# Pool adds up six squares in four more norms, and one block's final sum moves behind the convolution stage

## The chip, the cores and the metric

The kernel runs on the eight cores of one Trainium2 chip. Every core runs the same program on one prompt sequence of 2048 rows and 16 sample rows. The metric is the time of the slowest core in microseconds (us); lower is better. A core has TensorE (PE, matrix products), VectorE (DVE), ScalarE (ACT), GpSimd (Pool) and SyncE (SP). Each works off its own list of instructions in order, and they wait for one another with semaphores. Matmuls write to PSUM, eight banks of 512 fp32 columns; everything else lies in SBUF.

## The reference

One decoder layer in fp32, and a final norm:

```python
h = rmsnorm(r, g_mix);  proj = h @ w_in                  # u | B | C | h
y_pool = pooled means (windows 2, 4, 8, 16) @ w_pool;  y_conv = bg * causal_dwconv(cg * hv)
r = r + concat(y_pool, y_conv) @ w_out
h2 = rmsnorm(r, g_ffn);  up = causal_dwconv(h2 @ w_up);  a, v = split(up)
r = r + (silu(a) * v) @ w_down
r = r + sigmoid(rmsnorm(r, g_ple) @ w_ple_gate) * (p @ w_ple_proj)
y = rmsnorm(r, g_final)
# rmsnorm(x, g) = x * rsqrt(mean(x * x) + 1e-6) * g, the mean over 1024 channels
```

So each row of r is normed four times: "mix", "ffn", "ple" and "fin". Outputs are y and the last rows of the states.

## The kernel before

Channels lie on partitions (8 slices `k` of 128), rows along the free axis. The 2064 rows are cut into five blocks of 416, 416, 416, 408 and 408 columns. Tile 0 (t = 0) holds blocks 0 to 2, tile 1 holds blocks 3 and 4. For each tile the stages run in the order u_stage, conv_stage, out_stage (output projection, "po"), then up and down projections in three parts, where the last down projection ("pd") has a stage of its own, and gate_stage. The same 102 units of weights are streamed for each tile into a ring of ten slots; Pool issues these transfers (`weights(n)`, L1347), and an issue waits until PE is done with the unit ten before.

A norm works so. ScalarE squares slice k (L847) as soon as DVE has added it up (L1185). PE multiplies squares with a 128 x 128 matrix of ones (L643, `ones`), which sums over the partitions into one "stat" bank. ScalarE closes it with logarithm and exponential (L852, L866), and DVE applies root and gain to each slice (L1059), which gives the right-hand side H of the next stage. What `ones` multiplies is given by `terms` as a list. In a plain norm Pool first adds squares in pairs (L1404, `pairs_stage`), and each pair and each single square gets a ones-matmul. In a `chained` norm Pool makes three pairs and adds them up too (L1409), so that one matmul stands for six squares, and three are left: squares 6 and 7, and the chain. Before, the "ffn" and "ple" norms are chained in blocks 0, 1 and 3, where the next block's projection gives PE work until the sum is wanted. In blocks 2 and 4, the last of their tiles, "ffn" has three pairs and two singles (5 matmuls) and "ple" two pairs and four singles (6 matmuls). There PE issues the first two behind the projection's groups 6 and 7, and the others behind the first matmul group of the next stage (`mid` in up_stage, `bi == 0 and oc == 0` in gate_stage), since that group still uses the earlier H.

In the last block of a tile `pairs_stage` also issues one weight unit after every slice. In tile 0's "ple" stage it carries sums for block 4's "mix" norm as well (`fold`, L1360).

The final norm of block 2 is summed by `fold` too: four adds on Pool over GB, (0,2), (1,3), (4,1), (0,4), and one ones-matmul, which PE issues in block 4's output projection, after the stat of ("ffn", 3). Before, these adds stand in Pool's conv_stage of tile 1 ahead of j = 1. There DVE applies the final norm of block 0 (L1059, R<-R,VEC,RS), makes products of PSUM and SBUF (L1151), taps (L1158, and L1165 for the 16 sample columns) and pooling sums (L1074 to L1106). PE's L679 are the small pool projections, four of which for block 4 stand between the groups of block 3's output projection.

Of the kernel before, what the change touches and what calls it, by code (L numbers as in the profile page):

```python
# [18 lines left out]
LASTB = 4  # L19
# [75 lines left out]
def conv_subs(t, j):  # L95
    return SINGLES[t] if t == 1 and j == 3 else SUBS[t]
# [35 lines left out]
def last_adds(kind, b):  # L132

    return ((0, 2), (4, 5), (1, 3)) if (kind, b) == ("mix", 4) else ((0, 4),)
# [5 lines left out]
def sums_len(g):  # L140
    return 2 + g


def chained(kind, b):

    return kind in ("ffn", "ple") and b not in (2, LASTB)


def norm_plan():

    out = {}
    for b in range(NBLK):
        last = b in (2, 4)
        out["mix", b] = (0, {0: (1, 3, 5, 7), 1: (5, 7)}.get(b, ()))
        out["ffn", b] = (3, ())
        out["ple", b] = (2 if last else 3, ())
        out["fin", b] = (0 if b == LASTB else 3, ())
    return out


NORMS = norm_plan()


# [240 lines left out]
def build_pass(found):  # L404
# [41 lines left out]
    with es:  # L446
# [69 lines left out]
        def row(S, g, a, z, bi=0, nb=1):  # L516
            if S == (2,):
                return U2[:, g:g + 1, 16 + a:16 + z]
            return SCR[:, homes.scr["row", S, g], bi:bi + nb, 16 + a:16 + z]

        def sq_at(kind, b, k):

            if (kind, b) in FOLDED:
                return place_at(kind, b, PLACE[k])
            if kind == "fin":
                o = GSLOT[b] * BW
                return GB[:, GSQ[k], o:o + BN[b]]
            return h_at(b, k)

        def place_at(kind, b, p):  # L530

            if (kind, b) == ("mix", 3):
                o = p // 2 * BW
                return GB[:, 6 + p % 2, o:o + BN[b]]
            o = (0 if kind == "mix" else GSLOT[b]) * BW
            return GB[:, GPLACE[p], o:o + BN[b]]
# [14 lines left out]
        def terms(kind, b):  # L551

            if (kind, b) in FOLDED:
                return [("sum", add) for add in last_adds(kind, b)]
            pairs = NORMS[kind, b][0]
            if chained(kind, b):
                return [("sq", 6), ("sq", 7), ("pair", 0)]
            out = [("pair", m) for m in range(pairs)] + [("sq", k) for k in range(2 * pairs, 8)]
            if kind == "fin" and pairs:
                out[2], out[3] = out[3], out[2]  # L560
            return out
# [771 lines left out]
        def pool_program(e):  # L1333
# [3 lines left out]
            def weights(n):  # L1337

                for _ in range(n):
                    i = sent[0]  # L1340
                    if i == NUNIT * len(TILES):
                        return
                    if i >= NW:
                        w.wait_ge(pe_done, PE("unit", i - NW))
                    u, slot = i % NUNIT, i % NW
                    cols = unit_cols[u] * 128
                    e.dma_start(out=WS[:, slot, 0:cols], in_=wst_d[u, :, 0:cols]).then_inc(w_landed[slot], 16)  # L1347
                    sent[0] += 1

            def fold(kind, b, *adds):  # L1350

                for p, q in adds:
                    if (p, q) in ADD_SQ:
                        w.wait_ge(act_done, ACT("sq", kind, b, ADD_SQ[p, q]))
                    for before in ADD_AFTER.get((p, q), ()):
                        if kind == "fin" and before in DVE_ADDS:
                            w.wait_ge(dve_done, DVE("pair", kind, b, DVE_ADDS.index(before)))
                        else:
                            w.wait_ge(pool_done, POOL("add", kind, b, *before))
                    e.tensor_tensor(out=place_at(kind, b, p), in0=place_at(kind, b, p), in1=place_at(kind, b, q),  # L1360
                                    op=ALU.add).then_inc(pool_done, POOL.tick("add", kind, b, p, q))

            def conv_stage(t):
                sums = iter([g for g in range(4) for _ in range(sums_len(g))] if t else [])
                left = {g: sums_len(g) for g in range(4)}
                skip = [9]

                def some(n):
                    for _ in range(n):
                        if skip[0]:  # L1370
                            skip[0] -= 1
                            continue
                        g = next(sums, None)
                        if g is None:
                            return
                        left[g] -= 1
                        if left[g] == 0:
                            S = (LASTB,)
                            w.wait_ge(act_done, ACT("u", LASTB, g))
                            e.tensor_copy(out=UOUT[:, g, :], in_=row(S, g, NPR_LAST - 15, BN[LASTB])[:, 0, :]  # L1380
                                          ).then_inc(pool_done, POOL.tick("uout", g))
                for j in range(4):
                    if t == 1 and j == 1:
                        fold("fin", 2, (0, 2), (1, 3), (4, 1), (0, 4))
                    for S in conv_subs(t, j):
                        nf = FILL_LAST if t == 1 and j == 3 else FILL[t]
                        some(nf[0])
                        if LASTB in S:
                            o = 16 + NPR_LAST
                            w.wait_ge(dve_done, DVE("hv", j, S))  # L1390
                            e.tensor_copy(out=COUT[:, j, :],
                                          in_=SCR[:, homes.scr["cg", j, S], S.index(LASTB), o - 2:16 + BN[LASTB]]
                                          ).then_inc(pool_done, POOL.tick("cout", j))
                        some(nf[1] + nf[2])
                    weights(3)

            def pairs_stage(t, kind):
                blks = TILES[t]
                for bi, b in enumerate(blks):
                    for oc in range(8):  # L1400
                        if oc % 2 and oc // 2 < NORMS[kind, b][0]:
                            m = oc // 2
                            w.wait_ge(act_done, ACT("sq", kind, b, oc))
                            e.tensor_tensor(out=sq_at(kind, b, 2 * m), in0=sq_at(kind, b, 2 * m),  # L1404
                                            in1=sq_at(kind, b, 2 * m + 1),
                                            op=ALU.add).then_inc(pool_done, POOL.tick("pair", kind, b, m))
                            if m and chained(kind, b):
                                w.wait_ge(pool_done, POOL("pair", kind, b, m))
                                e.tensor_tensor(out=sq_at(kind, b, 0), in0=sq_at(kind, b, 0),  # L1409
                                                in1=sq_at(kind, b, 2 * m),  # L1410
                                                op=ALU.add).then_inc(pool_done, POOL.tick("chain", kind, b, m))
                        if t == 0 and kind == "ple":
                            fold("mix", 4, *{(1, 5): ((0, 1),), (2, 0): ((2, 3), (0, 2)),
                                             (2, 3): ((4, 5), (1, 3))}.get((bi, oc), ()))
                        if bi == len(blks) - 1:
                            weights(1)
                    if kind == "ple":
                        o = GSLOT[b] * BW
                        w.wait_ge(pe_done, PE("pd", b, 7))
                        e.dma_start(out=GB[:, 4:6, o:o + BW], in_=pT[b]).then_inc(p_landed[b], 16)  # L1420
# [260 lines left out]
```

## Time and profile before

| | |
|---|---|
| median of 3 runs | 819.93 us (819.39 to 820.9) |
| the profiled execution | 819.52 us, span of its slowest core (core 2) 817.9 us |
| spans of all cores | 816.6 to 817.9 us, mean granted clock 0.992 to 0.995 |
| PE matmul busy | 790.4 us, 97% |
| DVE, ACT, Pool busy | 559.2, 352.4, 336.7 us |
| a weight unit, issue to landing | 6.0 us |

Times of single instructions are from the span's start. The granted clock is given as a share of 2.4 GHz, so 0.50 is 1.2 GHz. In rows of the timeline "x3" merges three instructions, and the bracket gives the engine's idle time ahead and what ended it. Matmuls overlap, so a row's length is a bit more than the time to the next. PEld is the weight load that runs ahead of a matmul, and its start is the better mark of when PE goes on.

### The profile page before, as it was taken

What the parts mean: (1) busy time and instruction counts of PE and PEld (TensorE: products, weight loads), DVE (VectorE), ACT (ScalarE), POOL (GpSimd) and SP (SyncE); (2) the same over time, 40 slices, a digit from 0 to 9 for tenths busy, and PEclk for the clock granted to TensorE, in tenths of its full rate; (3) what the DMA queues carried; (4) which work ended last, traced back from release to release, by engine and by line L of the source; (5) the groups of instructions that cost most, each with busy time, mean ns of one, the idle gap of its engine ahead of it and who ended that gap; (6) DMA issues with size and microseconds to landing.
All of it is one profiled execution on the core that took longest, in us unless ns stands there. A gap on an engine that the chain in (4) does not pass through costs nothing.

```text
span 817.9 us, 12655 instructions; the slowest of 8 cores (816.6 to 817.9 us)
## 1 busy us (share of the span) xinstructions
PE 790.4 (97%) x4112; PEld 768.9 (94%) x4112; DVE 559.2 (68%) x821; ACT 352.4 (43%) x580; POOL 336.7 (41%) x425
## 2 busy tenths in 40 slices
PE   4899999999999999999999999999999999999994
PEld 3799999999999999999999999999999999999993
DVE  3477746877655775577755768886797876677456
ACT  2523334555202552455546554316552142355564
POOL 2110126254412446244448674425255155255552
PEclk9999999999999999999999999999999999999997
DMA  9864453355482436344365429695488976757534
GB/s 263 262 149 111 104 141 94 113 165 132 117 231 68 119 79 165 93 127 131 104 157 131 118 55 274 192 252 136 137 216 220 296 187 174 205 164 212 164 97 167
DMA packets 36063, 129.29 MB, mean 158 GB/s; under 512 B 4224, under 2 KB 6912, under 8 KB 35232
## 3 DMA queue, kind: packets, MB, share of 16 engines
q0 software_dynamic: 30928, 107.38, 49.3%
q1 hardware_dynamic: 5072, 21.10, 8.4%
q8 instruction: 35, 0.57, 0.3%
q14 instruction: 28, 0.23, 0.1%
HBM read 119.44 MB, written 9.88 MB: 158 GB/s over the span
## 4 chain that ended last, share of the span: by engine, by line
PE 86%; DVE 8%; issue 2%; ACT 1%; DMA 1%; DVEq 0%; SPq 0%; ACTq 0%
PE PS L614 66%; PE PS L600 16%; DVE SCR L1213 4%; PE PS L643 2%; PE PS L775 2%; DMA R<-xT 1%; DVE R L1059 1%; DVE SCR L1158 1%; DVE H L1059 1%; PE PS L679 0%; DVE GB L1172 0%; DVE SCR L1151 0%; DVE SCR L1083 0%; ACT PS L852 0%; DVE SCR L1074 0%
## 5 line engine op out<-in xcount | busy, mean ns | idle before, releaser
L614 PE MATMUL PS<-H,WS 128*128 128x418 f32 (+3 forms) x2560 | 494.4, 351 | 0.2
L614 PEld LDWEIGHTS PS<-H,WS 128*128 128x128 f32 x2560 | 477.8, 188 | 7.5 <-issue 1.6
L1213 DVE SCALAR_TENSOR_TENSOR SCR<-PS,VEC,SCR 128x832 f32<-128x832 f32 (+3 forms) x288 | 247.2, 872 | 73.9 <-ACT SCR L949 57.6
L1428 POOL TENSOR_TENSOR GB<-SCR 128x832 fp32r<-128x832 f32 (+3 forms) x72 | 112.3, 1560 | 200.8 <-DVE SCR L1213 123.7
L1347 POOL DMA_DIRECT2D WS<-wst x204 | 112.4, 555 | 169.3 <-PE PS L614 101.8
L949 ACT ACTIVATE SCR<-PS,VEC 128x832 f32<-128x832 f32 (+3 forms) x144 | 125.1, 875 | 114.7 <-PE PS L614 114.5
L614 PE MATMUL PS<-GB,WS 128*128 128x416 f32 (+1 forms) x712 | 137.5, 350 | 0.1
L614 PEld LDWEIGHTS PS<-GB,WS 128*128 128x128 f32 x712 | 132.8, 188 | 1.0 <-issue 0.3
L600 PE MATMUL PS<-GB,WS 128*128 128x416 f32 (+1 forms) x488 | 95.7, 350 | 1.1 <-DVE SCR L1213 0.6
L600 PEld LDWEIGHTS PS<-GB,WS 128*128 128x128 f32 x488 | 90.7, 188 | 2.8 <-issue 2.3
L1059 DVE SCALAR_TENSOR_TENSOR H<-R,VEC,PS 128x416 fp32r<-128x416 f32 (+1 forms) x104 | 61.4, 639 | 43.1 <-ACT PS L866 43.1
L847 ACT ACTIVATE H<-R 128x416 fp32r<-128x416 f32 (+1 forms) x98 | 50.7, 548 | 55.9 <-DVE R L1185 49.2
L954 ACT ACTIVATE SCR<-SCR 128x832 f32<-128x832 f32 (+3 forms) x72 | 52.4, 728 | 46.2 <-DVE SCR L1213 30.6
L1269 DVE TENSOR_TENSOR R<-PS,R 128x832 f32<-128x832 f32 (+2 forms) x48 | 41.1, 872 | 42.7 <-PE PS L614 30.3
L1443 POOL TENSOR_TENSOR R<-SCR,R 128x416 f32<-128x416 f32 (+1 forms) x39 | 45.2, 1163 | 30.9 <-DVE SCR L1296 29.7
L1185 DVE TENSOR_TENSOR R<-PS,R 128x416 f32<-128x416 f32 (+1 forms) x80 | 43.5, 582 | 18.5 <-PE PS L614 11.3
L1296 DVE SCALAR_TENSOR_TENSOR SCR<-SCR,PS 128x416 f32<-128x416 f32 (+1 forms) x40 | 23.1, 580 | 32.9 <-ACT SCR L986 17.8
L1404 POOL TENSOR_TENSOR H<-H 128x416 fp32r<-128x416 f32 (+1 forms) x28 | 30.1, 1079 | 36.6 <-ACT H L847 35.4
L600 PE MATMUL PS<-H,WS 128*128 128x432 f32 (+1 forms) x160 | 36.9, 387 | 4.3 <-DVE H L1059 4.3
L947 ACT ACTIVATE FOUT<-PS 128x18 f32<-128x18 f32 x44 | 8.0, 182 | 76.1 <-PE PS L614 76.1
L600 PEld LDWEIGHTS PS<-H,WS 128*128 128x128 f32 x160 | 32.0, 205 | 8.5 <-issue 7.0
L847 ACT ACTIVATE GB<-R 128x408 fp32r<-128x408 f32 (+1 forms) x48 | 25.6, 546 | 29.7 <-POOL R L1443 27.1
(77 smaller groups left out, 403.4 us busy)
## 6 DMA issues: line engine op xcount, KB each, us to landing
WS<-wst POOLq DMA_DIRECT2D x188, 512.0 KB, 6.0
yT<-R SPq DMA_DIRECT2D x4, 1664.0 KB, 9.9
WS<-wst POOLq DMA_DIRECT2D x16, 384.0 KB, 4.2
R<-xT SPq DMA_DIRECT2D x2, 1664.0 KB, 10.7
R<-xT SPq DMA_DIRECT2D x6, 416.0 KB, 7.8
R<-xT SPq DMA_DIRECT2D x3, 832.0 KB, 11.0
GB<-pT POOLq DMA_DIRECT2D x5, 416.0 KB, 4.9
SCR<-xT SPq DMA_DIRECT2D x1, 1664.0 KB, 13.3
```

Source lines behind the costliest of these rows:

```text
L600: ins = e.matmul(PS[:, homes.bank[name] + bi, 0:BN[c] + halo], lhs[:, k, :], rhs(c, k), start=i == 0, stop=i == nk - 1)
L614: ins = e.matmul(PS[:, homes.bank[name] + bi, 0:BN[c] + halo], lhs[:, k, :], rhs(c, k), start=k == 0, stop=k == nk - 1)
L847: e.activation(out=sq_at(kind, b, k), in_=norm_in(kind, b, k), func=AF.Square).then_inc(act_done, ACT.tick("sq", kind, b, k))
L949: e.activation(out=scr(A, S), in_=psv(bk, S, 2, n + 2), func=AF.Identity, scale=vcol(FW + 88 + c), bias=vcol(FB + c)).then_inc(act_done, A ...
L954: e.activation(out=scr(A, S), in_=scr(A, S), func=AF.Silu).then_inc(act_done, ACT.tick("silu", j, S))
L1059: e.scalar_tensor_tensor(out=r_at(b, k) if kind == "fin" else h_at(b, k), in0=norm_in(kind, b, k), scalar=vcol(gain + k), in1=root_at(kind ...
L1185: e.tensor_tensor(out=r_at(b, oc), in0=PS[:, homes.bank[name], 0:BN[b]], in1=r_at(b, oc), op=ALU.add).then_inc(dve_done, DVE.tick(*name))
L1213: e.scalar_tensor_tensor(out=scr(A, S), in0=psv(bk, S, 2 - d, n + 2 - d), scalar=vcol(FW + 44 * (2 - d) + c), in1=scr(A, S), op0=ALU.mult, ...
L1269: e.tensor_tensor(out=r_wide(S, oc), in0=psv(bk, S), in1=r_wide(S, oc), op=ALU.add).then_inc(dve_done, DVE.tick("dn", pi, oc, S))
L1347: e.dma_start(out=WS[:, slot, 0:cols], in_=wst_d[u, :, 0:cols]).then_inc(w_landed[slot], 16)
L1428: e.tensor_tensor(out=g_wide(S, j - PARTS[pi][0]), in0=scr(A, S), in1=scr(V, S), op=ALU.mult).then_inc(pool_done, POOL.tick("g", j, S))
L1443: e.tensor_tensor(out=r_at(b, oc), in0=SCR[:, homes.scr["gt", b, oc], 0, 16:16 + BN[b]], in1=r_at(b, oc), op=ALU.add).then_inc(pool_done, ...
```

## The change

All four "ffn" and "ple" norms of blocks 2 and 4 become chained: Pool makes three pairs and two chain sums, PE three ones-matmuls, all of them behind the first group of the next stage. For these blocks the chain is taken first, and squares 6 and 7 after it. The fold of ("fin", 2) moves from the convolution stage of tile 1 to the start of block 3's part of `pairs_stage`, so that it runs beside block 3's output projection.

```diff
 def chained(kind, b):
-    return kind in ("ffn", "ple") and b not in (2, LASTB)
+    return kind in ("ffn", "ple")
@@ norm_plan
-        last = b in (2, 4)
-        out["ple", b] = (2 if last else 3, ())
+        out["ple", b] = (3, ())
@@ terms
             if chained(kind, b):
-                return [("sq", 6), ("sq", 7), ("pair", 0)]
+                singles = [("sq", 6), ("sq", 7)]
+                return [("pair", 0)] + singles if b in (2, LASTB) else singles + [("pair", 0)]
@@ pool_program, conv_stage
                 for j in range(4):
-                    if t == 1 and j == 1:
-                        fold("fin", 2, (0, 2), (1, 3), (4, 1), (0, 4))
@@ pool_program, pairs_stage
                 for bi, b in enumerate(blks):
+                    if (kind, b) == ("ffn", 3):
+                        fold("fin", 2, (0, 2), (1, 3), (4, 1), (0, 4))
```

PE at the entry to tile 0's gate: ones-matmuls over H are for norm ("ple", 2), those over GB for ("mix", 4), L775 is the first projection of the embedding. Before:

```order
L614 MATMUL PS<-GB,WS 128x416 x7
L643 MATMUL PS<-H,ONES 128x416 [waits pool_done]
L614 MATMUL PS<-GB,WS 128x416 [waits dve_done]
L614 MATMUL PS<-GB,WS 128x416 x7
L643 MATMUL PS<-H,ONES 128x416 [waits pool_done]
L614 MATMUL PS<-H,WS 128x416 [waits w_landed2,dve_done]
L614 MATMUL PS<-H,WS 128x416 x7
L643 MATMUL PS<-H,ONES 128x416 [waits act_done] x4
L643 MATMUL PS<-GB,ONES 128x408
L643 MATMUL PS<-GB,ONES 128x408 [waits pool_done] x2
L775 MATMUL PS<-GB,WS 128x416 [waits w_landed4,dve_done]
```

And now:

```order
L614 MATMUL PS<-GB,WS 128x416 x7
L614 MATMUL PS<-H,WS 128x416 [waits w_landed2,dve_done]
L614 MATMUL PS<-H,WS 128x416 x7
L643 MATMUL PS<-H,ONES 128x416 [waits pool_done]
L643 MATMUL PS<-H,ONES 128x416 [waits act_done] x2
L643 MATMUL PS<-GB,ONES 128x408 x3
L775 MATMUL PS<-GB,WS 128x416 [waits w_landed4,dve_done]
```

The two ones-matmuls between the projection's groups are gone, and of the four behind the gate's first group three are left, of which the first waits for Pool.

Pool at the same place: L1404 are pairs, L1409 chain sums, L1360 the sums for block 4's "mix" norm. Before:

```order
L1347 DMA WS<-wst 128x1024 [waits pe_done] x2
L1404 TENSOR_TENSOR H<-H 128x416 [waits act_done]
L1360 TENSOR_TENSOR GB<-GB 128x408
L1360 TENSOR_TENSOR GB<-GB 128x408 [waits act_done]
L1347 DMA WS<-wst 128x1024 [waits pe_done] x5
```

And now:

```order
L1347 DMA WS<-wst 128x1024 [waits pe_done] x2
L1404 TENSOR_TENSOR H<-H 128x416 [waits act_done]
L1409 TENSOR_TENSOR H<-H 128x416 [waits pool_done]
L1360 TENSOR_TENSOR GB<-GB 128x408
L1360 TENSOR_TENSOR GB<-GB 128x408 [waits act_done]
L1347 DMA WS<-wst 128x1024 [waits pe_done] x2
L1404 TENSOR_TENSOR H<-H 128x416 [waits act_done]
L1409 TENSOR_TENSOR H<-H 128x416 [waits pool_done]
L1347 DMA WS<-wst 128x1024 [waits pe_done] x3
```

The second pair is followed by a chain sum, and a third pair and the last chain sum stand in the middle of the weight issues.

Pool from the end of tile 1's convolution stage on, now (before, the four L1360 stood further ahead, behind the first COUT copy and its three weight issues):

```order
L1389 COPY COUT<-SCR 128x18 [waits dve_done]
L1347 DMA WS<-wst 128x1024 [waits pe_done] x3
L1476 CAST H<-HSF 128x8x2
L1360 TENSOR_TENSOR GB<-GB 128x416 x2
L1360 TENSOR_TENSOR GB<-GB 128x416 [waits pool_done] x2
L1404 TENSOR_TENSOR H<-H 128x408 [waits act_done] x2
L1409 TENSOR_TENSOR H<-H 128x408 [waits pool_done]
```

The four adds are now ahead of block 3's pairs.

## Rows read from the trace of the kernel before

**Rows 1.** The page, part 4: shares of the chain that ended last.

```profile
PE 86%; DVE 8%; issue 2%; ACT 1%; DMA 1%; DVEq 0%; SPq 0%; ACTq 0%
```

**Rows 2.** Timeline of core 2: start, length, engine, line, what; entry to tile 0's up-projection.

```profile
137.95 1.09 POOL L1404 TENSOR_TENSOR H<-H 128x416 fp32r<-128x416 f32 x1 [0.54 <-PE PS L614]
...
138.87 2.06 ACT L847 ACTIVATE H<-R 128x416 fp32r<-128x416 f32 x4 [1.06 <-DVE R L1185]
138.99 1.10 POOL L1347 DMA_DIRECT2D WS<-wst  x2
...
139.61 1.68 PE L614 MATMUL PS<-H,WS 128*128 128x418 f32 x8
140.10 1.11 POOL L1404 TENSOR_TENSOR H<-H 128x416 fp32r<-128x416 f32 x1
...
141.32 0.49 PEld L643 LDWEIGHTS PS<-H,ONES 128*128 128x128 f32 x3 [0.38 <-issue]
```

**Rows 3.** Timeline, entry to tile 0's gate stage.

```profile
443.60 2.09 POOL L1360 TENSOR_TENSOR GB<-GB 128x408 fp32r<-128x408 f32 x2
...
445.58 0.84 PEld L643 LDWEIGHTS PS<-H,ONES 128*128 128x128 f32 x4
445.64 2.70 POOL L1347 DMA_DIRECT2D WS<-wst  x5
...
446.34 0.56 PEld L643 LDWEIGHTS PS<-GB,ONES 128*128 128x128 f32 x3
```

**Rows 4.** Timeline, entries to tile 1's up-projection and gate stage.

```profile
571.34 1.09 POOL L1404 TENSOR_TENSOR H<-H 128x408 fp32r<-128x408 f32 x1
...
770.38 2.70 POOL L1347 DMA_DIRECT2D WS<-wst  x5
...
772.30 0.87 PEld L643 LDWEIGHTS PS<-H,ONES 128*128 128x128 f32 x4
```

**Rows 5.** The chain in order of time (start, length, what), where it turns.

```profile
575.29 3.93 DVE H L1059 x7
...
621.71 8.26 PE PS L600 x43
```

**Rows 6.** Timeline of tile 1's convolution stage, and two lines' min/median/max (ns).

```profile
512.56 0.54 PE L679 MATMUL PS<-GB,WP 128*128 128x408 f32 x2
...
513.12 1.01 DVE L1151 TENSOR_TENSOR SCR<-PS,SCR 128x820 f32<-128x820 f32 x1 [2.79 <-PE PS L679]
...
517.18 5.44 POOL L1360 TENSOR_TENSOR GB<-GB 128x416 fp32r<-128x416 f32 x4
...
519.65 4.56 DVE L1059 SCALAR_TENSOR_TENSOR R<-R,VEC,RS 128x416 f32<-128x416 f32 x5
...
521.90 0.35 PE L679 MATMUL PS<-GB,WP 128*128 128x408 f32 x1
...
L1165 DVE SCALAR_TENSOR_TENSOR SCR<-SCR,VEC,CBASE x4: 236/236/871, 517.7 to 551.1; 128x16 f32<-128x16 f32 x4
...
L1059 DVE SCALAR_TENSOR_TENSOR R<-R,VEC,RS x24: 640/646/1478, 514.0 to 647.8; 128x416 f32<-128x416 f32 x24
```

**Rows 7.** Timeline, block 3's output projection in tile 1.

```profile
551.32 0.22 POOL L1476 CAST H<-HSF 128x16 fp32r<-128x16 f32 x1
...
552.62 0.42 PE L679 MATMUL PS<-GB,WP 128*128 128x408 f32 x1 [1.05 <-DVE R L1185]
...
553.75 2.10 POOL L1404 TENSOR_TENSOR H<-H 128x408 fp32r<-128x408 f32 x2 [2.21 <-ACT H L847]
...
555.99 1.07 POOL L1409 TENSOR_TENSOR H<-H 128x408 fp32r<-128x408 f32 x1
...
560.80 0.56 PEld L643 LDWEIGHTS PS<-H,ONES 128*128 128x128 f32 x3
```

**Rows 8.** Tile 0's start: core 2's timeline, then windows (length, PE busy, clock) of cores 2, 0.

```profile
27.89 4.85 PE L600 MATMUL PS<-H,WS 128*128 128x432 f32 x16 [2.17 <-DVE H L1059]
...
24.00:33.00 9.00, 6.83 (x27) 0.81 0.73 234
...
24.00:33.00 9.00, 6.18 (x32) 1.00 0.74 210
```

## The prediction

> **What bounds the kernel now.** I read the chain of waits first: 86% of the span lies on TensorE (PE) and 8% on VectorE (DVE) [rows 1]. So PE is the engine to follow: what makes it wait is paid in full unless a later wait takes it up. Then I read the order of time at the five places that the diff touches, on PE, on Pool and on the engines between.
>
> At the entry to the up-projection of tile 0 PE runs the first matmul group over H (139.61, 8 matmuls, about 1.5 us) and then has a small idle piece before it loads for the ones-matmuls of norm ("ffn", 2) at 141.32. ScalarE's last square ended at 138.87 + 2.06 = 140.93, and Pool's third pair sum at 140.10 + 1.11 = 141.21. So PE already waits for Pool there, by 0.11 us of signal time [rows 2]. Pool has no free time before it: pair at 137.95, two weight DMA issues at 138.99, pair at 140.10. At the entry to the gate of tile 0 the first four ones-matmuls of ("ple", 2) begin at 445.58, behind squares alone [rows 3]. The same two patterns stand in tile 1, behind the pair at 571.34 and the issues at 770.38 [rows 4]. From 575 to 622 the chain lies on DVE and ScalarE and then returns to PE [rows 5], so a later norm there moves DVE as well as PE.
>
> **Four norms: what goes, what comes.** Per ffn norm two ones-matmuls go (5 to 3), per ple norm three (6 to 3): ten in all, each about 0.19 us apart (three load in 0.56) [rows 7], so 1.9 us of PE work. That is the gain meant, and it is a bound from below: it counts only if PE does not wait afterwards. It does. The first of the three that are left now needs Pool's second chain sum, and Pool adds in order. A chain sum costs 0.14 of gap plus 1.07, so 1.21 us (the two pairs end at 553.75 + 2.10 = 555.85, the chain sum runs 555.99 to 557.06) [rows 7].
>
> First place, norm ("ffn", 2). Before the release Pool now does pair, chain, two weight issues, pair, chain. That is 2 x 1.21 = 2.42 us more than before, and its squares are ready in time, so nothing shortens it. PE, DVE and ScalarE all stand behind it: **+2.4 us**. The two matmuls taken out ahead only make PE arrive 0.38 earlier and wait longer: it has about 140.75 behind it and goes on at 143.75, a stop of 3.0 us. Bounds: +2.0 (if Pool's sums overlap more) to +2.6.
>
> Second place, norm ("ple", 2). Before, only two pairs were asked of Pool here, and none late. Now, from the end of pair 1 at about 443.63 [rows 3]: chain 1.21 (444.84), two sums of block 4's norm 2.09 (446.93), two weight issues 2 x 0.54 (448.0), pair 1.08 (449.1), chain 1.21 (450.3), signal 0.11 (450.4). Then three ones-matmuls 0.56 (450.96), where the loads on GB now start; before they started at 446.34. **+4.6 us**; PE stands still from about 445.3 to 450.4, 5.1 us. Bounds +4.0 to +5.0. ScalarE's closing of the norm, its table load and the first tanh come later by the same, so the gate stage keeps its own pattern.
>
> Third place, norm ("ffn", 4): the pattern of the first, with the same two extra sums. PE and DVE are late alike, and the chain there [rows 5] has no slack between them: **+2.4 us**, bounds +2.0 to +2.6.
>
> Fourth place, norm ("ple", 4) [rows 4]. Pair 1 ends at about 770.42; chain 1.21 (771.63), two issues 1.08 (772.7), pair 1.06 (773.8), chain 1.21 (774.97), signal 0.11, three ones-matmuls 0.56: 775.64. Before, the fourth ended at 772.30 + 0.87 = 773.17. **+2.5 us**, bounds +2.0 to +2.8. Of the weight units, three per place are issued 2.4 us later (4.6 at the second). They are sent ten units ahead of use and land some 6 us after issue, while the six units before them take PE over 9 us: no charge.
>
> **The moved sum of ("fin", 2).** Pool's four adds ran at 517.18 for 5.44 us, 1.36 each. Beside them DVE's five applies that read two SBUF tensors took 4.56 us, and the 16-column tap took 0.871 against 0.236 for its three sisters [rows 6]. Two such applies alone take 1.21 (median 0.646 each, longest 1.478), so five should take about 3.0. DVE thus lost 1.6 + 0.6 = 2.2 us. Is DVE on the path? Its next product starts where the applies end, 524.1, though the matmuls it reads were over at 521.90. At the first such place the product begins 0.56 after PE's next line (513.12 against 512.56) [rows 6]; so it could start at 522.46, and the gain stops at 524.12 - 522.46 = 1.66 us. From there DVE works almost without idle to 551, and PE stops for it at 552.62 (1.05 us) and shorter before and behind [rows 7], about 2 us in all. So **-1.7 us**, bounds -2.2 and 0.
>
> This pair of engines is where a page bears on the case. The rows show that both lose: Pool about 0.3 us an add, DVE 2.2 in all. The Trainium skill, page "SBUF — State Buffer", section "Who interferes with whom", says that a VectorE instruction with two SBUF inputs and a GpSimd instruction that reads SBUF exclude one another for the whole instruction. By that, and by the rows' busy times alone, the stretch of both is their sum, 4.3 + 3.2 = 7.5 us, where the trace has 517.18 to 524.21, 7.0; it agrees, and at the new place, where DVE adds a PSUM operand, it would charge nothing.
>
> The four adds now stand behind the HSF copy, ahead of block 3's pairs. The copy ends at 551.54, or 549.9 with the 1.7 taken off. Four adds of 1.07 and two gaps of 0.14: 554.4. Block 3's pairs, chains and last chain took 553.75 to 559.3, 5.55 us, so they now end at 559.95, and PE may load at 560.06. PE's third ones-load would be at 561.17 - 1.66 = 559.51 [rows 7]. So **+0.55 us** is given back, bounds 0 and +1.2. Block 2's own sum is needed later than that and is hidden.
>
> **What the stops do to the clock.** After a stop of 2.17 us (PE had run ones-matmuls before it) PE restarted at 27.89 at the full 2.4 GHz and then fell: 9 us hold a mean grant of 0.81, which is 3.4 us at 1.2 GHz. Core 0 had the same stop and kept 1.00 [rows 8]. Of the other six, three fell as core 2 did and three kept it. The new stops, three of 3.0 us and one of 5.1, are all longer, so I expect falls at most of them on most cores, and the time is that of the slowest. A fall of 3.4 us costs at most 1.7 where PE alone sets the pace, and nothing where DVE does. I take 0.7 each, below the middle, because in the third and fourth place PE has DVE or ScalarE beside it: **+2.8 us**, bounds 0 and +6.8.
>
> The Trainium skill, "TensorE: Matmul & The Clock Gate", section "What's actually happening", says that 1.2 GHz is the resting state and 2.4 GHz is granted for activity. By it a stall costs more than its length; the fall after 27.89 agrees, and core 0 shows that not every stall does.
>
> **The sum.** 2.4 + 4.6 + 2.4 + 2.5 = 11.9; less 1.7, plus 0.55: 10.8; with the clock 13.6. The profiled execution took 819.52 (span 817.9), 0.4 below the median of the runs, 819.93. So 819.5 + 13.6 + 0.4, about **833.6 us**.
>
> **Rivals.** (1) The stops come as worked out, but the clock holds: 819.9 + 10.8 = 830.7. For it: core 0 at 24 to 33. Against: the new stops are longer. (2) The clock falls everywhere at full price and the moved sum brings nothing: 819.9 + 11.9 + 0.55 + 6.8 = 839. Against: it needs every bound at its end on one core. (3) The other side: the chain sums are hidden. If Pool's last chain sum were done before ScalarE's last square, nothing would wait, PE would keep its 1.9 us, and the moved sum 1.1: 819.9 - 3.0 = 816.9, faster. It decides at the release: Pool must be ready by 140.93 at the first place, but its three sums and two issues already run to 141.21 there without the chains. For it only that the weight issues' spans on Pool may be partly not real. (4) The second place is hidden by the gate stage, which has waits of its own on DVE, so that only about 7 remain of 11.9: 819.9 + 6 = 826. Against: ScalarE and DVE start that stage from the same release.
>
> **How the numbers follow.** The forecast, 829.5 to 838: 0.70, the clock rival (830.7) lies in that range and holds 0.25 of it. Rival 4 and other partial cover, 822 to 829: 0.15. Rival 2, above 838: 0.09. Rival 3: 0.03; that they cancel within the measurement: 0.03. To leave no more than 0.2 out, the range is 828.5 to 838.5. A measurement of this kernel can tell about 0.2%, 1.6 us, from no change: faster 0.03, same 0.03, slower 0.94.
>
> **What would show it.** In the trace after: PE idle before the ones-matmuls at four places, released by Pool's chain sum, of about 3, 5, 3 and 3 us; the loads on GB after the second at about 453.4; a grant of 0.5 for some 3 us behind them. In the convolution stage of tile 1 the five applies in about 3.0 us, and no 1 us stop before the second late pool projection. At block 4's first ones-matmuls some 0.5 us of waiting for Pool. Wrong it would be if PE's wait were released by ScalarE's squares, if the gate stage ended at its old time, or if the grant stayed at 1.00.

## The result, and the profile after

The changed kernel took 848.36 us (median of 6 runs: five of 847.3 to 849.2, one of 885.1), against 819.78 before (6 runs, 819.4 to 820.9). The ratio is 1.034 [1.033, 1.035]: slower by 28.6 us. The prediction said 833.6 and at most 838.5. The direction is right and the size is not. The profiled execution took 847.36.

The spans and mean granted clocks of all cores, in the profiled run after:

```profile
core 0: 845.2 us, clock 0.949
core 1: 842.9 us, clock 0.953
core 2: 835.4 us, clock 0.975
core 3: 835.0 us, clock 0.975
core 4: 833.7 us, clock 0.983
core 5: 832.4 us, clock 0.983
core 6: 844.9 us, clock 0.953
core 7: 845.8 us, clock 0.949
```

Before, the eight cores lay within 1.3 us of one another. Now they fall into three kinds, and the kinds go by neighbouring pairs. Cores 4 and 5 grew by 15.6 and 16.7 us, 2 to 3 us more than the forecast of 13.6. Cores 2 and 3 grew by 17.5, and cores 0, 1, 6 and 7 by 26 to 29. So there are two questions: is the sum right on a core like 4, and what do the others pay besides?

The page of core 7, parts 1 and 4 (part 4 answers to [rows 1]), and the clock line of part 2:

```profile
PE 809.5 (96%) x4102; PEld 792.1 (94%) x4102; DVE 557.4 (66%) x821; ACT 354.5 (42%) x580; POOL 345.2 (41%) x435
...
PEclk9999998999999999999998888888889999999998
...
PE 91%; DVE 3%; POOL 2%; issue 1%; ACT 1%; DMA 1%; SPq 0%; DVEq 0%; POOLq 0%; ACTq 0%
```

PE is busy for 19 us more than on core 2 before (790.4), although it has ten matmuls fewer. Nine slices in the middle of the clock line say 8, and those are where its matmuls got longer. Pool now holds 2% of the chain.

What PE waited for, core 7 (total us, times, longest):

```profile
PE PS L643 <- POOL H L1409: 11.9, 4, 4.9
```

Four waits for Pool's last chain sum, 11.9 us. **The stops are there, at the four places named, and released by what was named.** The same four on core 4, which answer to [rows 2], [rows 3] and [rows 4] (start, length, what, idle ahead and its releaser):

```profile
143.79 1.38 PE L643 MATMUL PS<-H,ONES 128*128 128x416 f32 x3 [2.84 <-POOL H L1409]
...
455.19 1.38 PE L643 MATMUL PS<-H,ONES 128*128 128x416 f32 x3 [4.88 <-POOL H L1409]
...
585.47 0.79 PE L643 MATMUL PS<-H,ONES 128*128 128x408 f32 x3 [2.64 <-POOL H L1409]
...
788.21 1.36 PE L643 MATMUL PS<-H,ONES 128*128 128x408 f32 x3 [2.81 <-POOL H L1409]
```

2.84, 4.88, 2.64 and 2.81, where the forecast was 3, 5, 3 and 3. Pool on core 7 at the second place shows the five steps of the sum in their order:

```profile
446.58 1.08 POOL L1404 TENSOR_TENSOR H<-H 128x416 fp32r<-128x416 f32 x1
447.81 1.09 POOL L1409 TENSOR_TENSOR H<-H 128x416 fp32r<-128x416 f32 x1
...
448.86 2.06 POOL L1360 TENSOR_TENSOR GB<-GB 128x408 fp32r<-128x408 f32 x2
450.87 1.10 POOL L1347 DMA_DIRECT2D WS<-wst  x2
451.98 1.08 POOL L1404 TENSOR_TENSOR H<-H 128x416 fp32r<-128x416 f32 x1
453.20 1.06 POOL L1409 TENSOR_TENSOR H<-H 128x416 fp32r<-128x416 f32 x1
```

**Behind a stop the clock falls**, as forecast: in this profile to 0.50 on seven cores at the first stop, on all eight at the second and the fourth, and on four at the third, where the other four ran at 0.81. The ones-matmuls of the first place on core 4, then on core 0 (min/median/max ns):

```profile
L643 PE MATMUL PS<-H,ONES x3: 548/548/683, 143.8 to 144.6; 128*128 128x416 f32 x3
```

```profile
L643 PE MATMUL PS<-H,ONES x3: 350/353/429, 143.3 to 143.8; 128*128 128x416 f32 x3
```

Core 4 is at 1.2 GHz already when it goes on, core 0 still at 2.4. So the three ones-matmuls at the restart took 1.38 us on core 4 and 0.81 on core 0: some 0.5 us more, a thing that the sum of the stop had not counted.

**And then the level that was not forecast.** Windows of core 7 around the second stop (length; busy us and count of PE, PEld, DVE, ACT, Pool; granted clock; DMA share; GB/s):

```profile
454.00:456.00 2.00, 1.60 (x5) 1.57 (x6) 0.00 (x0) 0.12 (x1) 2.00 (x5) 0.50 1.23 348
456.00:458.00 2.00, 2.00 (x8) 1.92 (x7) 0.00 (x0) 1.82 (x4) 0.51 (x1) 0.50 0.78 193
...
460.00:462.00 2.00, 2.00 (x13) 1.98 (x12) 1.18 (x2) 0.54 (x2) 1.06 (x2) 1.00 1.00 291
462.00:464.00 2.00, 2.00 (x12) 2.00 (x11) 0.76 (x2) 1.51 (x3) 1.09 (x3) 0.87 0.81 262
464.00:466.00 2.00, 2.00 (x11) 2.00 (x11) 1.65 (x4) 1.07 (x2) 1.59 (x2) 0.81 0.03 8
...
464.00:624.00 160.00, 158.63 (x750) 158.27 (x750) 110.65 (x186) 69.77 (x129) 71.03 (x92) 0.81 0.48 143
...
626.00:646.00 20.00, 20.00 (x109) 19.89 (x108) 16.96 (x23) 10.51 (x18) 10.80 (x10) 1.00 0.63 206
```

The fall to 0.50 ends before 460, the grant is 1.00 for some 3 us, and then it is 0.81 for 160 us without a break, with PE busy for 158.6 us of it. After that it is 1.00 again under the same load. The same 160 us on core 4:

```profile
464.00:624.00 160.00, 155.48 (x817) 153.32 (x817) 122.87 (x199) 75.50 (x140) 76.91 (x97) 0.99 0.54 160
```

750 matmuls against 817: 67 fewer, and at 0.19 us each that is 12.7 us of work left over. The closings of the norms (ScalarE, L852) say the same. Against the profile before, core 7 was 10.5 us late and core 4 10.8 at the closing of ("ple", 2); at that of ("ffn", 4) it was 24.6 and 13.8. Call it a spell: 0.81 for some 160 us on a pair of cores. Cores 0, 1, 6 and 7 had it from 463, cores 2 and 3 from about 796 to the end, cores 4 and 5 not at all.

So on a core without a spell the change cost some 16 us, and a spell about 12 more. Of the six runs only this one was profiled; where the spells of the others began is not on record. The 0.81 in [rows 8] is another matter: that is the mean of a window with 3.4 us at 0.50 in it.

### The profile page after: what moved, and what is told of

It is laid out like the page before. It is cut to its first block, busy times and chain, and to the rows that moved or that the text cites. A ratio compares the mean times of both kernels' runs of the same rounds, so it can differ in the third digit from the quotient of the medians.

```text
span 845.8 us, 12642 instructions; the slowest of 8 cores (832.4 to 845.8 us)
## 1 busy us (share of the span) xinstructions
PE 809.5 (96%) x4102; PEld 792.1 (94%) x4102; DVE 557.4 (66%) x821; ACT 354.5 (42%) x580; POOL 345.2 (41%) x435
## 4 chain that ended last, share of the span: by engine, by line
PE 91%; DVE 3%; POOL 2%; issue 1%; ACT 1%; DMA 1%; SPq 0%; DVEq 0%; POOLq 0%; ACTq 0%
PE PS L614 71%; PE PS L600 15%; PE PS L643 2%; PE PS L775 2%; DVE H L1059 1%; DVE R L1185 1%; POOL H L1404 1%; DMA R<-xT 1%; POOL H L1409 1%; PE PS L679 0%; DVE R L1059 0%; POOL WS L1347 0%; ACT H L847 0%; ACT PS L852 0%; ACT PS L866 0%
## 5 line engine op out<-in xcount | busy, mean ns | idle before, releaser
L614 PE MATMUL PS<-H,WS 128*128 128x418 f32 (+3 forms) x2560 | 510.2, 359 | 0.0
L614 PEld LDWEIGHTS PS<-H,WS 128*128 128x128 f32 x2560 | 495.6, 196 | 5.4 <-issue 0.2
L614 PEld LDWEIGHTS PS<-GB,WS 128*128 128x128 f32 x712 | 134.4, 191 | 0.7
L600 PEld LDWEIGHTS PS<-GB,WS 128*128 128x128 f32 x488 | 92.4, 192 | 1.2 <-issue 0.6
L1185 DVE TENSOR_TENSOR R<-PS,R 128x416 f32<-128x416 f32 (+1 forms) x80 | 43.5, 580 | 20.7 <-PE PS L614 13.6
L1404 POOL TENSOR_TENSOR H<-H 128x416 fp32r<-128x416 f32 (+1 forms) x30 | 32.1, 1073 | 34.9 <-ACT H L847 34.7
L600 PEld LDWEIGHTS PS<-H,WS 128*128 128x128 f32 x160 | 33.1, 212 | 8.1 <-issue 7.2
L643 PE MATMUL PS<-H,ONES 128*128 128x416 f32 (+1 forms) x54 | 17.8, 434 | 20.7 <-POOL H L1409 11.9
## 6 DMA issues: line engine op xcount, KB each, us to landing
R<-xT SPq DMA_DIRECT2D x2, 1664.0 KB, 10.5
R<-xT SPq DMA_DIRECT2D x3, 832.0 KB, 10.8
```

Source lines behind the costliest of these rows:

```text
L600: ins = e.matmul(PS[:, homes.bank[name] + bi, 0:BN[c] + halo], lhs[:, k, :], rhs(c, k), start=i == 0, stop=i == nk - 1)
L614: ins = e.matmul(PS[:, homes.bank[name] + bi, 0:BN[c] + halo], lhs[:, k, :], rhs(c, k), start=k == 0, stop=k == nk - 1)
L1185: e.tensor_tensor(out=r_at(b, oc), in0=PS[:, homes.bank[name], 0:BN[b]], in1=r_at(b, oc), op=ALU.add).then_inc(dve_done, DVE.tick(*name))
```

## The experiments

The experiments ran on two other chips. Spells were common there, in the kernel before as well. Whole runs there fall into those with a spell and those without, so each kernel is compared by its undisturbed cores, in all of its runs: a core with a mean grant over 0.97, and its own span. The figures are medians over these cores, with their number in brackets; single ones spread by 1 to 3 us around them. The kernel before has 817.1 on the first chip (the profiled run), 818.1 (52) on the second, and 817.5 (34) and 817.7 (94) on the third. Most of the expectations are in times of whole runs, which lie some 2 us above these spans (819.8 on the first chip), so what is compared below is the difference to the kernel before.

### One half of the change at a time

Only the fold moved (e1_fold):

```diff
@@ conv_stage
-                    if t == 1 and j == 1:
-                        fold("fin", 2, (0, 2), (1, 3), (4, 1), (0, 4))
@@ pairs_stage
+                    if (kind, b) == ("ffn", 3):
+                        fold("fin", 2, (0, 2), (1, 3), (4, 1), (0, 4))
```

> The kernel before with the moved sum of ('fin', 2) alone. Forecast as it was made: 1.66 us from the convolution stage less 0.55 for block 3's pairs, so 818.8 us. Theory from the trace after: the same 1.66 us is won and given back, because the 16-column tap of block 4 (three SBUF operands) meets the moved adds and takes 2.27 us instead of 0.24; then the time is 819.8 to 820.3 and PE stands still about 1.8 us ahead of the second late pool projection. No granted clock below 1.00 between 40 and 800 us by either.

Measured: undisturbed cores 818.3 (26), before 818.1. No gain and no loss, where 1.1 us less was forecast; the second theory holds. The trace says why. Core 0 at the new place:

```profile
548.83 2.27 DVE L1165 SCALAR_TENSOR_TENSOR SCR<-SCR,VEC,CBASE 128x16 f32<-128x16 f32 x1
...
548.94 4.54 POOL L1360 TENSOR_TENSOR GB<-GB 128x416 fp32r<-128x416 f32 x4
...
552.42 0.43 PE L679 MATMUL PS<-GB,WP 128*128 128x408 f32 x1 [1.82 <-DVE R L1185]
```

DVE's last tap on the 16 sample columns reads three SBUF tensors. Before it took 0.24 us there; now it takes 2.27, held up beside Pool's first two adds. DVE's additions of block 3's residual stand behind it, and PE stops for them at the second late pool projection for 1.82 us, where it had stopped for 1.05 [rows 7]. The gain of the convolution stage came as forecast (here too the five applies took 2.89 us instead of 4.56), and it was lost again here. One of the eight cores (core 5) fell to 0.50 behind this stop, which neither theory had.

Only the four norms (e2_norms): the changed kernel with the fold back in its old place:

```diff
@@ conv_stage
+                    if t == 1 and j == 1:
+                        fold("fin", 2, (0, 2), (1, 3), (4, 1), (0, 4))
@@ pairs_stage
-                    if (kind, b) == ("ffn", 3):
-                        fold("fin", 2, (0, 2), (1, 3), (4, 1), (0, 4))
```

> The change without the moved sum: four norms chained, the adds of ('fin', 2) where they were. If all of the loss comes from the norms: 848 us, within 1 us of the changed kernel, with a granted clock of 0.81 for some 160 us on several cores. If the moved sum has a part in it: 820 plus 16 (the cores that kept their clock), near 836.

Measured: 832.8 (20 cores), so +14.7. The norms are the whole loss of an undisturbed core, and the fold adds nothing either way. Three of the four whole runs took 848.4 to 848.9, as the first theory has it, but not for its reason: in the profiled one the spell began at 34 us, ahead of the first chained norm. The run without a spell took 835.45.

### One norm at a time

Norm ("ple", 2) alone (e3_ple2), and norm ("ffn", 2) alone (e5_ffn2), each from the kernel before. The excerpt shows the first; the number of pairs and the order of the terms are changed to match, and e5_ffn2 names its own norm:

```diff
-    return kind in ("ffn", "ple") and b not in (2, LASTB)
+    return kind in ("ffn", "ple") and (b not in (2, LASTB) or (kind, b) in (('ple', 2),))
```

> The kernel before with the norm ('ple', 2) alone chained: one stop of PE of 5 us. Theory that one stop with its restart is enough for the granted clock of 0.81: 819.8 + 5.0 + 0.5 + 12.5, so 838. Rival that it takes the history of several stops: 825.3, clock back at 1.00 within 10 us of the restart on all cores.

> The kernel before with the norm ('ffn', 2) alone chained: one stop of PE of 3.0 us at 141. On cores that never show a granted clock of 0.81 the later stages are 2.4 us late from the stop and 1.8 to 2.4 us more from matmuls at 1.2 GHz behind it, together 4.9 as in the changed kernel, so 825. Rival that the restart is free, as the prediction's 0.7 says: 823.

Measured: 823.7 (34 cores, before 818.1): +5.6. And 821.3 (28 cores, before 817.5): +3.8, between the 4.9 of the theory and the 3 or so of its rival. All six whole runs of e3_ple2 had a spell (841.2 to 842.5), but in its profile it began at 34 us on cores 6 and 7, ahead of the stop, and the clock of the other six was back at 1.00 within 10 us of the restart: that one stop brings a spell is not shown. The two places of tile 1 are left with 14.7 - 5.6 - 3.8 = 5.3. Against forecast stops of 4.6, 2.4 and, for the two together, 4.9, these are 1.0, 1.4 and 0.4 us more.

### The stops filled

PE runs useless ones-matmuls into the norm's bank while it waits; the first real one then starts the bank anew. Nothing else changes (e4_fill):

```diff
@@ ones(kind, b), first term
+                        if kind in ("ffn", "ple") and b in (2, LASTB):
+                            first = 0 if b == 2 else 3
+                            for _ in range({('ffn', 2): 15, ('ple', 2): 25, ('ffn', 4): 14, ('ple', 4): 14}[kind, b]):
+                                e.matmul(stat_at(kind, b), ONES[:, :], h_at(first, 0), start=True, stop=True)
```

> The changed kernel, and PE runs 15, 25, 14 and 14 matmuls of no use into the stat bank ahead of the ones-matmuls of the four norms, so that it waits as long but is not idle. Theory that the idle PE brings the clock down and the restart brings 0.81: no granted clock under 1.00 from 40 to 800 us, and the time is the stops alone, 819.8 + 2.4 + 4.6 + 2.4 + 2.5 = 831.7. Rival that more work on Pool or a higher draw of the chip brings the 0.81: 845 or more.

Measured: 830.6 (30 cores of 32), 2.2 us under the norms alone on the same chip (832.8) and 12.5 above before. The second place, core 4:

```profile
447.72 4.83 PE L633 MATMUL PS<-H,ONES 128*128 128x416 f32 x25
452.82 0.81 PE L647 MATMUL PS<-H,ONES 128*128 128x416 f32 x3 [0.26 <-POOL H L1413]
```

The time that PE waits is spent all the same, and the fall is gone: three ones-matmuls in 0.81 us instead of 1.38. None of the eight cores fell at the four places. Three fell at another, around 560 to 566, behind PE's stop of 1.82 us at block 3's pool projection, where the expectation had none. What is left, 12.5, is the price of the stops and of these falls; forecast were 11.9 less 1.1 for the fold, which brought nothing.

Once more beside the changed kernel on one chip, with one matmul less in each stop (e11_fill4: 14, 24, 13, 13), and with the second stop alone filled (e10_fill2: 25):

> The changed kernel with 14, 24, 13 and 13 matmuls of no use in the four stops. Undisturbed cores 829 to 832 (817.7 plus the stops, 11.9 to 12.5), so 3.5 to 4 us less than the changed kernel on the same chip: what its falls of the clock cost. Spells of 0.81, where there are any, begin at the kernel's start only, as in the kernel before. Rival that Pool's and ScalarE's work brings them: as many as in the changed kernel, and in its middle.

> The changed kernel with 25 matmuls of no use in the second stop (norm ('ple', 2)) alone. On undisturbed cores 0.6 to 1.2 us less than the changed kernel, since the granted clock does not fall there: 831 to 834. Theory that a restart starts the spells: none begins between 445 and 480, they may begin after the other stops.

Measured: changed kernel 832.4 (32 cores), e11_fill4 830.9 (46), e10_fill2 833.3 (36). All four filled gained 1.5 us, less than half of the 3.5 to 4 expected; the second alone gained nothing, where 0.6 to 1.2 was expected. In both profiles the spells began at 34 us, as was expected; but the profile of the changed kernel beside them has no spell to compare with. Windows of core 4, columns as above, the changed kernel:

```profile
145.00:150.00 5.00, 5.00 (x20) 4.79 (x19) 2.68 (x4) 2.13 (x3) 0.58 (x2) 0.66 1.07 286
...
560.00:565.00 5.00, 3.12 (x16) 2.56 (x15) 4.37 (x8) 2.61 (x6) 4.66 (x6) 1.00 0.87 310
580.00:590.00 10.00, 7.36 (x32) 6.93 (x31) 4.40 (x9) 4.35 (x8) 5.93 (x9) 0.83 0.99 280
```

e11_fill4:

```profile
145.00:150.00 5.00, 5.00 (x28) 4.92 (x27) 3.04 (x4) 2.17 (x4) 0.91 (x2) 1.00 1.03 279
...
580.00:590.00 10.00, 9.67 (x53) 9.34 (x52) 5.04 (x9) 2.25 (x4) 4.01 (x6) 1.00 1.01 268
```

e10_fill2:

```profile
560.00:565.00 5.00, 4.43 (x14) 4.13 (x15) 2.90 (x6) 3.59 (x8) 4.56 (x5) 0.66 0.54 153
580.00:590.00 10.00, 7.36 (x32) 6.92 (x31) 4.24 (x9) 3.93 (x8) 5.65 (x8) 0.83 1.02 267
```

A fall takes eight of 28 matmuls out of its 5 us. Much of this comes back; that DVE and ScalarE set the pace behind a stop would explain it, and is argued, not shown. And e10_fill2 shows a further fall at 560 to 565, behind the stop of 1.82 us at block 3's pool projection. Every kernel with the fold plainly moved has that stop. Behind it six cores of eight fell in e10_fill2 and six in e11_fill4, three in e4_fill, one in e1_fold, one in the changed kernel here and none in its profile on the first chip. So part of what filling gained was given back there. What makes the fall at this place frequent or rare stays open.

### A stop without the norm

The kernel before, with useless VectorE additions in a row behind tile 0's last down projection, for which PE waits ahead of the ones-matmuls of ("ple", 2). No norm is changed. Four additions (e7_delay4) gave a stop of 2.6 us where 2 was expected, eight (e7_delay8, with 7 for 3 in the wait) one of 5.4:

```diff
@@ DVE, behind proj_stage(t, "pd", "ple"), t == 0
+                    for k in range(4):
+                        if k:
+                            w.wait_ge(dve_done, DVE("delay", k - 1))
+                        v = h_at(0, k % 8)[:, 0:414].bitcast(F32).rearrange("p (a b) -> p a b", b=18)
+                        e.tensor_tensor(out=FOUT[:, 0:23, :], in0=v, in1=v, op=ALU.add).then_inc(dve_done, DVE.tick("delay", k))
@@ PE, ahead of ones("ple", 2)
+                                w.wait_ge(dve_done, DVE("delay", 3))
```

> The kernel before, norms untouched, but DVE makes 4 additions of no use after tile 0's last projection and PE waits for them ahead of the ones-matmuls of ('ple', 2): a stop of about 2 us and nothing else changed. Theory that a stop is paid with its length, and with matmuls at 1.2 GHz after it on some cores: plus 2.0 to 2.7, so 822 to 823 on cores without a grant of 0.81.

> The same with 8 additions, a stop of about 5 us. Theory that the chained norm's cost at the second place is the stop and nothing of Pool's or the norm's own: the stages behind are 5.0 us late, as in the kernel with ('ple', 2) alone chained, and the grant falls to 0.50 in the stop on all cores, so 825 to 826 on cores without 0.81. Rival that the added work on Pool matters: 2 us less than that kernel.

Measured: 820.3 (22 cores) and 823.9 (26), before 817.5: +2.8 and +6.4, each a little above what was expected. Core 0 with eight additions, the stop and the window behind it:

```profile
450.95 1.73 PE L643 MATMUL PS<-H,ONES 128*128 128x416 f32 x4 [5.34 <-DVE FOUT L1335]
```

```profile
445.00:465.00 20.00, 14.66 (x67) 14.07 (x66) 10.92 (x19) 9.08 (x17) 8.28 (x12) 0.83 0.61 165
```

A bare stop of 5.34 us costs 6.4: itself, and 1.1 that we put down to the fall. All eight cores fell. With four additions two of the four undisturbed cores in the profile fell. So nothing in the work of the chained norm is needed to explain its price at this place (5.6 for a stop of 5.1); waiting there is enough. VectorE is late too in this experiment, as it is behind the chained norm. Neither profile has a spell that begins behind this stop.

### The fold where nobody is in its way

Two kernels from the one before, both with the adds taken out of conv_stage. e8_foldlate has the moved fold, and Pool waits for DVE's first addition of block 3, so that the adds start behind the tap. e12_behind has it one block later, behind block 3's pairs, and its ones-matmul at step 7 of block 4's projection instead of behind the stat of ("ffn", 3):

```diff
@@ e8_foldlate, pairs_stage
+                    if (kind, b) == ("ffn", 3):
+                        w.wait_ge(dve_done, DVE("po", 3, 0))
+                        fold("fin", 2, (0, 2), (1, 3), (4, 1), (0, 4))
```

```diff
@@ e12_behind, pairs_stage
+                    if (kind, b) == ("ffn", 4):
+                        fold("fin", 2, (0, 2), (1, 3), (4, 1), (0, 4))
@@ PE, block 4's output projection
-after={3: closing(t, blks[bi - 1])}
+after={3: closing(t, blks[bi - 1]), 7: lambda: ones("fin", 2) if t == 1 else None}
```

> The kernel before with the moved sum alone, and Pool waits for DVE's first addition of block 3's output projection before the four adds, so that none of them meets the 16-column tap of block 4. Theory of the shared port: the tap takes 0.24 us again, the 1.66 us of the convolution stage is kept less up to 1.2 us that block 3's chain is late, so 0.5 to 1.5 us less than the kernel with the sum moved plainly, 818.5 to 819.5. Rival that the convolution stage wins nothing: no difference between the two.

> A version meant to beat both: norms as in the kernel before, the four adds of ('fin', 2) behind block 3's pairs, where Pool was idle for 5.5 us, and PE's ones-matmul of ('fin', 2) four steps later in block 4's projection. Theory of the shared port: 1.66 us are won in the convolution stage and nothing is given back, undisturbed cores 815.9 to 816.5 against 817.7 of the kernel before. Rival that the gain is taken up behind, as with the sum before block 3's pairs: 817.3.

e8_foldlate: 817.2 (22 cores, before 817.5), so 0.3 us better, and 0.5 better than the plainly moved sum, the lower edge of what was expected. Core 0:

```profile
548.50 0.23 DVE L1165 SCALAR_TENSOR_TENSOR SCR<-SCR,VEC,CBASE 128x16 f32<-128x16 f32 x1
...
550.06 4.59 POOL L1360 TENSOR_TENSOR GB<-GB 128x416 fp32r<-128x416 f32 x4 [1.38 <-DVE R L1185]
...
560.25 0.42 PE L643 MATMUL PS<-H,ONES 128*128 128x408 f32 x1 [1.25 <-POOL H L1410]
```

The tap is back at 0.23 us and no longer stops PE. But the pairs behind the adds are now late, and PE waits 1.25 us for Pool at block 4's first ones-matmuls: the third cost of the forecast (0.55, at most 1.2), which had not shown in the plainly moved sum, because there PE, held up by DVE, came to this place later still (560.81 on core 0 of e1_fold, 558.46 here).

e12_behind: 815.8 (72 cores), before 817.7 (94 cores) on the same chip: 1.9 us faster. Core 2 has a tap of 0.24 us and no stop of PE at the second late pool projection:

```profile
549.58 0.24 DVE L1164 SCALAR_TENSOR_TENSOR SCR<-SCR,VEC,CBASE 128x16 f32<-128x16 f32 x1
...
551.19 0.38 PE L679 MATMUL PS<-GB,WP 128*128 128x408 f32 x1
```

Its whole runs without a spell took 818.86 to 819.96, those of before 819.47 to 821.0. The ratio of whole runs is 0.9989 [0.9971, 1.0006], which does not exclude no change. The gain is seen core by core; it is small.

### The changed kernel on another chip

The changed kernel itself (e9_after), unchanged, beside 16 runs of the kernel before:

> The changed kernel once more, beside the others of this call. Theory: on cores without a granted clock of 0.81 the span is 832 to 835; spells of 0.81 begin, where they do, within some us of PE's restart after a stop. Rival: they begin at any place.

Measured: undisturbed cores 832.4 (32), before 817.7: +14.7, within the theory. Whole runs without a spell 834.65, 835.3 and 835.81; ratio 1.018 [1.014, 1.022]. In the profiled run no core had a spell, with stops and falls as on the first chip, so where its spells begin on this chip is not shown.

The spell was counted in every run by the core's mean clock (0.97 or less). On the first chip 44 of 48 cores had one in the changed kernel, and two more the short one from 796 (mean clock 0.975). The kernel before has its clocks on record there for one run, with none; its other five runs, all within 821 us, leave no room for one. On the other two the kernel before had it on 20 of 72, 22 of 56 and 34 of 128 cores, the changed one on 16 of 48, e11_fill4, with its stops filled, on 18 of 64, e12_behind on 32 of 104. In every profile there that caught one it begins at the kernel's own start, not behind a stop of the change. A few runs were longer than one such spell makes them: 863.2 (the kernel before), 874.7 (the changed one), 907.0 (e10_fill2), with mean clocks down to 0.83; none of them was profiled. Core 0 of e12_behind, whose span is 832.5, and core 2, with 816.3:

```profile
35.00:190.00 155.00, 155.00 (x722) 153.70 (x722) 101.57 (x150) 55.58 (x84) 39.54 (x51) 0.81 0.44 119
```

```profile
35.00:190.00 155.00, 154.91 (x807) 150.03 (x806) 112.79 (x164) 63.94 (x95) 45.87 (x56) 1.00 0.48 137
```

85 matmuls fewer, 16 us. So a spell needs no new stop, and the third chip has it no more often in the changed kernel than in the one before. Where a profile shows one begin, it is always within some 10 us behind a restart of PE: that of the kernel's start, the one at 454, the one at 788. That the restart is the cause was not shown: most restarts are followed by none. Why the first chip spared the kernel before and hardly ever the changed one stays open, and with it whether the new stops brought the spells there.

## Why the prediction was wrong

**The four stops: right.** Forecast 2.4, 4.6, 2.4 and 2.5, together 11.9. On core 4 the closings of the four norms moved by 3.0, 5.0, 2.3 and 3.0, together 13.4, of which about 1 us is the ones-matmuls that ran at 1.2 GHz; the kernel with filled stops has 12.5 in all. Releaser, place and length were as said. The ten matmuls saved brought nothing, because PE waits behind them.

**The clock behind the stops: right in kind, the size left between bounds.** Forecast +2.8 (0.7 at each). Filled stops are worth 2.2 and 1.5 us in two comparisons; this may be too little, since the filled kernels have falls of their own at 560. On core 4 of the first chip the ones-matmuls at 1.2 GHz cost about 1 us, and what came late between the four norms another 2.7. The first place pays most of that, +1.8 from the norm to the next stage's end; behind the last nothing is added.

**The moved sum: the sign was wrong.** Forecast -1.7 + 0.55; measured +0.2 (e1_fold). The failed sentence is that at the new place, "where DVE adds a PSUM operand, it would charge nothing". It looked at DVE's additions and passed over the one instruction ahead of them that still reads SBUF. Its row was even quoted: the 16-column tap at 0.871 against 0.236 [rows 6]. The 0.55 for late pairs did not show either, since PE came to them later; once the tap was out of the way it was 1.25. The Trainium skill, page "SBUF — State Buffer", section "Who interferes with whom", has the engine that issues second blocked for the whole instruction of the other, whatever the size of its own. The trace agrees that the tiny one can pay for the long one: 2.27 us for a tap of 0.24, about the length of two of Pool's adds (four took 4.54). The prediction's own test of the rule, 7.5 against 7.0 us, agreed only roughly. That the tap was held for two adds, and though its row starts 0.11 us ahead of the first, the traces do not explain.

**What is missing from the sum: the spell.** On undisturbed cores the forecast of 13.6 stands against 14.7 (second and third chip) and about 16 (core 4, first chip). It is this near in part by luck: the moved sum was 1.3 too low, the stops were a little low, and on the second and third chip the clock came out a little high against them. With that the kernel would have taken about 835, inside the range, and the runs without a spell on the third chip did. On the first chip each run was about 13 us longer. The prediction knew of a grant of 0.50 and of 1.00 and of nothing between, so "a fall of 3.4 us costs at most 1.7" was its bound for a clock that changed; the term was short by a level and by a length. The step that failed is the upper bound of the clock, 6.8 us for the slowest core. In its place the runs show a grant of 0.81 for some 160 us, in which core 7 ran 67 matmuls fewer than core 4: 12.7 us, on top of the falls. What brings it stays open.

The page "TensorE: Matmul & The Clock Gate" of the Trainium skill, section "Seeing it yourself", tells of such a level, 13/16 of the clock (0.81), once three cores of a die run dense matmuls, held while the load lasts. The level agrees with the traces (0.81). The rest does not: the kernel before had PE 97% busy at a mean grant of 0.992 to 0.995 on all eight cores over its 817 us, spells took pairs of cores and ended after some 160 us with the load unchanged. It was there to be weighed as a rival: one spell of a length then unknown.

**Rivals.** "The clock holds" fell with the windows at 0.50. "All bounds" (839) had the fold right and the falls too dear. "Chain hidden" and "gate hides" fell with the waits of 2.6 to 4.9 us, all paid.

## What to carry to other kernels

Before you hand the last link of a sum to a slower engine, lay out that engine's queue up to the release: on the path one add on Pool (1.2 us with its gap) outweighs the two or three matmuls (0.19 each) that it saves. When you move an SBUF-bound add, look at every SBUF-reading instruction of VectorE at the new place, the tiny ones too, and then at who is behind; the best place here was one block later. And read the clock and span of every core before you read the slowest: if they fall into groups, work the sum out on the undisturbed group and price the other apart.

## What the hardware showed that was not expected

- A third granted level, 0.81, on pairs of cores (0 and 1, 2 and 3, 4 and 5, 6 and 7), for some 160 us at a time. It costs 12 to 17 us, and wherever a profile holds its beginning, that is behind a restart.
- A stop of 2.6 us was enough for a fall to 0.50 on half of the undisturbed cores, one of 5.4 us on all eight; behind one of 1.8 us it came on none to six of eight, by kernel and run. On core 4 it cost 0 to 1.8 us until the next norm.
- A VectorE instruction on 16 columns took 2.27 us instead of 0.24 beside Pool's adds of 1.1 us.
- Useless matmuls in all four stops kept the clock at 1.00 there and gained 1.5 to 2.2 us; in the second stop alone they gained nothing, and in the filled kernels three to six cores of eight fell behind a later stop of 1.8 us, against one or none in the changed kernel.
